# A hybrid streaming encoder on eight cores: mask before finish, a search shared otherwise between two engines, out-projection products inside the attention's tail

## The chip, the cores and the metric

The kernel runs on all 8 cores of one Trainium2 chip; each core computes its own rows of the prompt, with no exchange between cores. The metric is device time in microseconds of the slowest core. In a core TensorE multiplies, VectorE and ScalarE do elementwise work, GpSimd (POOL in the profile) helps them, and SyncE issues most DMAs. Each engine runs its own instruction list in order and waits on semaphores.

## What is computed

Two layers of an encoder for a prompt of 1024 rows and a sample of 64 new rows with caches. Cut to what matters:

```python
for layer in range(DEPTH):                       # DEPTH = 2
    xp, xs = rmsnorm(hp, norm_mix[layer]), rmsnorm(hs, norm_mix[layer])
    if layer % 2 == 0:
        # one projection: aq, ak, av, iq, ik, iw, bq, bk, bv
        # A: score[t,s] = sum_h iw[t,h] * relu(iq[t,h] . ik[s]); keep the 256 best keys
        #    of each row (topk), softmax attention over them, 8 heads, 2 kv heads
        # B: band attention over own chunk and 8 before, 8 heads, plus rel_bias[h, k - q]
        #    logits = q . k * HEAD_DIM ** -0.5 + bias
        mix = concat([out_a, out_b]) @ w_out_even
    else:
        # C: sliding window of 128, 16 heads, 2 kv heads, with sinks in the softmax
        mix = band(q, k, v) @ w_out_odd
    h = h + mix
    h = h + (silu(rmsnorm(h) @ w_gate) * (rmsnorm(h) @ w_up)) @ w_ffn_out
```

## The kernel before, in words

**Tiles.** A core owns a tile of 128 rows (OWN, slot 7) and also computes the tile before it (HALO, slot 6; on core 0 this holds the sample). Layer 0 projects eight slots. A projection unit is one group of columns for one slot: layer 0 has 26 units (ikv 0 to 7, iq 8 and 9, bk 10 to 15, bv 16 to 21, bq 22 and 23, aq 24 and 25), layer 1 has six (ckv, cq0, cq1, each OWN then HALO). Unit by unit, ScalarE squares, VectorE sums (`sums`), GpSimd makes the factors (`rstd`), VectorE scales and rotates (`finish`), TensorE turns the result (`turn`, two units later) and ScalarE copies the turned queries or keys (`turned_out`), or VectorE blends them with a cache.

**Weights** come in chunks of up to 2048 columns into a ring of four. ScalarE rounds a chunk to the high half (line 405), and the low half (line 410) is shared: GpSimd does `pool_share` columns, VectorE the rest (`split_lo_rest`). All products use high and low halves.

**Scores and search.** In units 12 and 13 TensorE also makes 32 score pieces. The choice of the best keys is a binary search over bits: per bit VectorE counts (line 1410), compares and moves the bound, three items of the list `SEARCH`. The search of the HALO tile has to end before attention step 8, that of the OWN tile before step 12. ScalarE searches the OWN tile's upper 16 bits and its highest low bits by itself (`own_items`), VectorE takes over for the last 8 (`OWN_LATE`). `ITEMS_AFTER` and `OWN_AFTER` say how many items follow each unit, `ITEMS_AT_STEP` how many each attention step; ScalarE does one per step up to step 4 and the rest at step 5.

**Attention, layer 0**: 16 steps of two heads: steps 0 to 3 B OWN, 4 to 7 B HALO, 8 to 11 A HALO, 12 to 15 A OWN. In a step TensorE makes logits (line 768), VectorE masks them (line 1683), ScalarE takes exponentials (line 1099), TensorE turns the probabilities (line 795), ScalarE copies them (line 1113), TensorE multiplies by the values (line 811). At the end of a group of heads VectorE inverts the sums, TensorE spreads them (line 822), VectorE scales, ScalarE and GpSimd make high and low halves of the heads. For B, GpSimd adds band mask and bias ahead of time (`biased`); ScalarE has scaled the biases by 8 once (line 1073). TensorE's logits of step n wait for the mask of step n-1.

**Attention, layer 1**: six steps of four heads: four OWN, then two HALO. Rows shared with the next core are blended by VectorE (`take_columns`, `take_queries`, `take_heads`).

**Out projection**: eight sums m, each of two parts (o_hl[0] and o_hl[1]); one part of the first four sums goes first, as soon as its heads are made, then the others (`out_project`). The FFN follows: 22 units up, 8 sums down.

## Time and profile before

| | us |
|---|---|
| profiled execution | 751.35 |
| its span, core 4 (slowest) | 749.4 |
| fastest core's span (core 1) | 739.9 |
| two timed runs | 754.99 and 813.98, median 784.49 |
| TensorE busy | 695.8, 93% of the span |
| VectorE, ScalarE, GpSimd busy | 503.7, 406.4, 489.9 |

TensorE's busy time is the sum of its products' durations; a product that waits inside counts as busy. By the chain of work that ended last, 76% of the span is TensorE. Layer 0 projects until about 193 us, its attention lasts to 292, the FFN to 513; layer 1 projects to 546, its attention lasts to 582, the out projection to 607.

### The profile page before, as it was taken

The numbers are of one execution on the slowest core, as the hardware profiler recorded it, in microseconds if no ns is written. First come the engines' busy times: TensorE is split into PE (matmuls) and PEld (weight loads), VectorE is DVE, ScalarE is ACT, GpSimd is POOL, SyncE is SP. The second block draws the span as 40 slices with busy tenths as digits, with TensorE's granted clock in tenths as the row PEclk, the third lists the DMA queues.
The fourth block names the chain that finished last, engine by engine and source line by source line (L and its number), as shares of the span: only waits on it lengthen the run. The fifth ranks groups of instructions, "written<-read, shape, count | busy, mean of one in ns | idle before, by whom it ended". The sixth has DMA issues, their size and how long they took to land.

```text
span 749.4 us, 12010 instructions; the slowest of 8 cores (739.9 to 749.4 us)
## 1 busy us (share of the span) xinstructions
PE 695.8 (93%) x4390; PEld 593.4 (79%) x4390; DVE 503.7 (67%) x999; ACT 406.4 (54%) x665; POOL 489.9 (65%) x503
## 2 busy tenths in 40 slices
PE   1988999999898899999999999999867899999998
PEld 1987746888675667888888888888745899999998
DVE  3676387998898951856555564545586479998542
ACT  5732355796595894644444434445368356565441
POOL 2468711607972641668777777877963288999894
PEclk9999999998998999998898899998989999999999
DMA  8945900008101300745444434555433066775572
GB/s 238 284 156 159 308 1 0 30 1 278 66 1 57 113 2 1 245 147 191 176 169 178 155 118 160 187 194 199 165 113 114 1 225 225 251 258 209 196 235 69
DMA packets 21626, 110.09 MB, mean 147 GB/s; under 512 B 2880, under 2 KB 5184, under 8 KB 12480
## 3 DMA queue, kind: packets, MB, share of 16 engines
q1 hardware_dynamic: 19552, 107.69, 42.3%
q10 hardware_dynamic: 2016, 1.64, 0.7%
q8 instruction: 35, 0.57, 0.3%
q14 instruction: 23, 0.19, 0.1%
HBM read 107.02 MB, written 2.29 MB: 146 GB/s over the span
## 4 chain that ended last, share of the span: by engine, by line
PE 76%; DVE 5%; ACT 5%; POOL 3%; issue 3%; DVEq 0%; ACTq 0%; POOLq 0%
PE s_banks L842 15%; PE bank L842 15%; PE s_banks L843 7%; PE bank L843 7%; PE s_banks L691 4%; PE s_banks L693 4%; PE s_banks L692 4%; PE s_banks L768 4%; PE bank L811 3%; PE bank L795 3%; PE bank L670 2%; PE s_banks L841 2%; POOL w_lo L410 2%; ACT PT L1113 1%; ACT w_hi L405 1%
## 5 line engine op out<-in xcount | busy, mean ns | idle before, releaser
L410 POOL TENSOR_TENSOR w_lo<-raw,w_hi 128x320 fp32r<-128x320 f32 (+6 forms) x323 | 346.8, 1102 | 152.5 <-ACT w_hi L405 150.9
L405 ACT ACTIVATE w_hi<-raw 128x2048 fp32r<-128x2048 f32 (+3 forms) x102 | 175.3, 1719 | 162.8 <-PE s_banks L841 71.8
L410 DVE TENSOR_TENSOR w_lo<-raw,w_hi 128x768 fp32r<-128x768 f32 (+5 forms) x93 | 115.1, 1238 | 37.2 <-ACT w_hi L405 37.2
L842 PE MATMUL s_banks<-xg_hl,w_hi 128*128 128x512 f32 (+1 forms) x420 | 135.5, 379 | 1.9 <-DVE x L1723 1.9
L843 PE MATMUL s_banks<-xg_hl,w_lo 128*128 128x256 f32 (+1 forms) x420 | 110.7, 263 | 0.0
L842 PE MATMUL bank<-h_hl,w_hi 128*128 128x512 f32 (+1 forms) x336 | 104.6, 374 | 0.0
L691 PE MATMUL s_banks<-w_hi,act_hi 128*128 128x512 f32 (+1 forms) x192 | 75.5, 393 | 15.7 <-POOL w_lo L410 15.7
L842 PEld LDWEIGHTS s_banks<-xg_hl,w_hi 128*128 128x128 f32 x420 | 81.8, 195 | 10.0 <-issue 2.0
L843 PE MATMUL bank<-h_hl,w_lo 128*128 128x256 f32 (+1 forms) x336 | 87.4, 260 | 0.0
L843 PEld LDWEIGHTS s_banks<-xg_hl,w_lo 128*128 128x128 f32 x420 | 82.6, 197 | 1.2
L692 PE MATMUL s_banks<-w_hi,act_lo 128*128 128x512 f32 (+1 forms) x192 | 72.6, 378 | 0.0
L693 PE MATMUL s_banks<-w_lo,act_hi 128*128 128x512 f32 (+1 forms) x192 | 72.6, 378 | 0.0
L842 PEld LDWEIGHTS bank<-h_hl,w_hi 128*128 128x128 f32 x336 | 63.8, 190 | 7.4
L843 PEld LDWEIGHTS bank<-h_hl,w_lo 128*128 128x128 f32 x336 | 64.5, 192 | 0.4
L842 PE MATMUL bank<-xg_hl,w_hi 128*128 128x512 f32 (+1 forms) x196 | 63.5, 380 | 0.0
L691 PEld LDWEIGHTS s_banks<-w_hi,act_hi 128*128 128x128 f32 x192 | 38.6, 201 | 30.3 <-issue 26.0
L843 PE MATMUL bank<-xg_hl,w_lo 128*128 128x256 f32 (+1 forms) x196 | 51.7, 264 | 0.0
L1410 DVE TENSOR_SCALAR_CACHE_REDUCE flags<-score,ranking 128x896 bf16<-128x896 int16 (+2 forms) x40 | 46.9, 1172 | 1.2
L1247 POOL TENSOR_SCALAR head_rstd<-head_ss,tok_eps 128x8 f32<-128x8 f32 (+2 forms) x24 | 9.5, 397 | 56.4 <-DVE head_ss L1447 55.2
L693 PEld LDWEIGHTS s_banks<-w_lo,act_hi 128*128 128x128 f32 x192 | 38.0, 198 | 5.3
L1113 ACT ACTIVATE PT<-bank 128x512 f32<-128x512 f32 (+1 forms) x68 | 33.3, 564 | 16.3 <-PE bank L795 16.1
L692 PEld LDWEIGHTS s_banks<-w_hi,act_lo 128*128 128x128 f32 x192 | 38.1, 198 | 4.4
(214 smaller groups left out, 1450.3 us busy)
## 6 DMA issues: line engine op xcount, KB each, us to landing
raw<-in_w SPq DMA_DIRECT2D x66, 1024.0 KB, 5.4
raw<-in_w SPq DMA_DIRECT2D x32, 704.0 KB, 4.0
x_stage<-in_x_slots SPq DMA_DIRECT2D x8, 512.0 KB, 8.8
raw<-in_w SPq DMA_DIRECT2D x2, 656.0 KB, 10.7
consts<-in_consts SPq DMA_DIRECT2D x1, 1037.5 KB, 14.1
bias<-in_bias SPq DMA_DIRECT2D x1, 1028.0 KB, 7.5
score<-in_a_mask SPq DMA_DIRECT2D x1, 1024.0 KB, 5.1
kT_b<-in_cache_b_kT SPq DMA_DIRECT2D x1, 1024.0 KB, 10.5
```

Of the source, the lines that this page charges most:

```text
L405: act.activation(w_hi[i % RING][:, 0:w], raw[i % RING][:, 0:w], ACT.Copy).then_inc(hi_made, 1)
L410: return eng.tensor_tensor(w_lo[i % RING][:, c0:c1], raw[i % RING][:, c0:c1], w_hi[i % RING][:, c0:c1].bitcast(F32), ALU.subtract)
L691: pe.matmul(out, x_hi(k), hi, start=(k == 0), stop=False)
L692: pe.matmul(out, x_lo(k), hi, start=False, stop=False)
L693: mm = pe.matmul(out, x_hi(k), lo, start=False, stop=(k == KT - 1))
L768: mm = pe.matmul(dst[:, c:c + w], query(job, pair, r), keys(job, pair, r, c // P, w), start=True, stop=True)
L795: mm = pe.transpose(pt_bank(no)[:, P * m:P * m + P], src, ident[:])
L811: mm = pe.matmul(bank(6)[64 * half:64 * half + 64, P * place_:P * place_ + P], values(job, pair, half, b), PT[:, c:c + P], start=(b == 0), ...
L842: pe.matmul(out[:, 0:2 * n], hi, x_hl[:, :, 0:n], start=first, stop=False)
L843: return pe.matmul(out[:, 0:n], lo, x_hl[:, 0, 0:n], start=False, stop=False)
L1113: act.activation(PT[:, c:c + w], pt_bank(no)[:, 0:w], ACT.Copy).then_inc(s.pt_out, 1)
L1410: ins = dve.tensor_scalar(flags, src, b_, None, ALU.is_ge, ALU.add, accum_out=at_least[:, ts])
```

## The change

Eight edits, in the order of the diff: the HALO unit of cq1 and its attention steps stand between the two halves of the OWN heads in layer 1 (a third group of heads); the score pieces start at unit 11; ScalarE makes ten low bits of the OWN search (`OWN_LATE` 6), and the items are spread otherwise; for four chunks of layer 1 GpSimd's share is 3/8; biases are left unscaled and the B queries are scaled by 1/8 instead; in layer 0 the logits of step 0 are masked before units 24 and 25 are finished; `early_products` puts one part of sums 0 to 3 of the out projection into the last attention steps; the columns, queries and heads of layer 1 are blended in another order, and an exponential of one column in FFN 0 loads that table.

```diff
-         [(0, OWN), (0, HALO), (1, OWN), (1, HALO), (2, OWN), (2, HALO)]]
+         [(0, OWN), (0, HALO), (1, OWN), (1, HALO), (2, HALO), (2, OWN)]]
-FIRST_PIECE_UNIT = 12
+FIRST_PIECE_UNIT = 11
-OWN_LATE = 8
+OWN_LATE = 6
-ITEMS_AFTER = {12: 4, 13: 4, 14: 6, 15: 3, **{u: 10 for u in range(16, 22)}, 22: 3, 23: 3, 24: 3}
-ITEMS_AT_STEP = [1, 5, 6, 6, 5, 5, 5, 5] + [6] * 4
+ITEMS_AFTER = {11: 4, 12: 4, 13: 6, 14: 6, 15: 3, **{u: 10 for u in range(16, 22)}, 22: 3, 23: 3, 24: 3}
+ITEMS_AT_STEP = [0, 5, 5, 5, 4, 3, 5, 5] + [5] * 4
-OWN_AFTER = {13: 1, 14: 1, 15: 1, **{u: 2 for u in range(16, 22)}, 18: 3, 20: 3, 22: 1, 23: 2}
+OWN_AFTER = {12: 1, 13: 1, 14: 2, 15: 2, **{u: 2 for u in range(16, 22)}, 22: 1, 23: 1, 24: 1, 25: 1}
-PLANS = [..., Plan([Job("C", 0), Job("C", 1)], 2, 3)]
+PLANS = [..., Plan([Job("C", 0, 0), Job("C", 1), Job("C", 0, 1)], 2, 3)]
...
+            if PROJ[1] + 3 <= i < OUT[1] + 1:
+                return CHUNKS[i] * 3 // 8
-                part = pool_share(i) // (2 if i >= UP[1] or i < 2 else 4)
+                part = pool_share(i) // (2 if i >= UP[1] or i < 2 or PROJ[1] + 3 <= i < OUT[1] + 1 else 4)
-            return bank(7 if u >= len(UNITS[layer]) - LATE else 3)
+            return bank(7 if u >= len(UNITS[layer]) - LATE - 1 + layer else 3)
-            sp.wait_ge(unit_mm, last_unit(0, 3) + 1)
+            sp.wait_ge(unit_mm, last_unit(0, 3) - 1)
             sp.dma_start(bias[:], a["bias"]).then_inc(bias_in, 16)
...
+            def part_product(layer, m, half):
+                i, n, early = OUT[layer] + m // 2, (N0, N1)[layer], 1 - layer
+                for k in range(4):
+                    c = P * (KT * (m % 2) + 4 * half + k)
+                    mm = wide_product(bank(m % 4), n, w_hi[i % RING][:, c:c + P], w_lo[i % RING][:, c:c + P],
+                                      o_hl[half][:, k, :, N0 - n:N0], half == early and k == 0, half != early and k == 3)
+                return mm
+            def early_products(layer, rows):
+                if 0 in rows:
+                    pe.wait_ge(asem[layer].logit, (4 if layer else 2) * len(PLANS[layer].steps))
+                    pe.wait_ge(heads_kept if layer else asem[0].o_lo, 2)
+                for m in rows:
+                    if m % 2 == 0:
+                        wait_split(pe, OUT[layer] + m // 2)
+                    part_product(layer, m, 1 - layer)
...
                     if n == layer:
-                        pe.wait_ge(tr_out, count_units(turned, layer, len(UNITS[layer]) - 1 - LATE))
+                        pe.wait_ge(tr_out, count_units(turned, layer, len(UNITS[layer]) - 2 + layer - LATE))
...
+                    if n == n_steps + plan.pv_lag - 2:
+                        early_products(layer, range(1))
+                    if n == n_steps + plan.pv_lag - 1:
+                        early_products(layer, range(1, 4))
...
-                heads_made = heads_kept if layer else s.o_lo
-                pe.wait_ge(heads_made, (2, 3)[layer])
-                for m in range(4):
-                    if m % 2 == 0:
-                        wait_split(pe, OUT[layer] + m // 2)
-                    part(m, early)
-                pe.wait_ge(heads_made, 4)
+                pe.wait_ge(heads_kept if layer else s.o_lo, 4)
...
-                    if layer == 0 and u == n_units - LATE - 1:
-                        act.wait_ge(bias_in, 32)
-                        act.activation(bias[:], bias[:], ACT.Copy, scale=HD ** 0.5).then_inc(bias_made, 1)
...
-                    if n < LATE:
+                    if n < LATE and (layer or n):
                         store(layer, len(UNITS[layer]) - LATE + n)
                         turned_out(layer, len(UNITS[layer]) - LATE + n)
...
                     if n < n_steps:
                         exps(n)
+                    if n == 0 and layer == 0:
+                        store(0, len(UNITS[0]) - LATE)
+                        turned_out(0, len(UNITS[0]) - LATE)
...
                 h_hi(FUNITS - 1)
+                if layer == 0:
+                    act.activation(own_side[:, 0:1], computed[:, 0:1], ACT.Exp)
...
-                    if layer == 0 and u == len(UNITS[0]) - 1:
+                    if layer == 0 and u == len(UNITS[0]) - LATE:
                         biased(PLANS[0])(0)
...
+                dve.wait_ge(asem[1].o_lo, (1, 2, 4)[g])       # take_heads(g), after each group of heads
...
                 if layer:
                     token_mean(4, 4, SLOTS)
                     token_factors(4, SLOTS)
-                    take_columns()
...
-                    early = u and (opens_pair or u == n_units - 1 or layer == 0 and len(pieces_in(u)))
+                    early = u and (opens_pair or layer and u == n_units - 1 or layer == 0 and len(pieces_in(u)))
...
                     sums(layer, u)
+                    if layer == 0 and u == n_units - 1:
+                        mask_logits(0, 0)
                     if u and not early:
                         finish(layer, u - 1)
...
+                    blend(layer, u - 2)
-                    if layer and u in (1, 2, 4, 5):
+                    if layer and u in (1, 2, 4):
                         split_lo_rest(dve, PROJ[1] + 3 + u if u < 3 else OUT[1] + u - 4)
+                    if layer and u == 3:
+                        take_columns()
...
-                    if layer and n == LATE - 1:
-                        take_queries(len(UNITS[1]) - 1)
+                    if layer and n == 0:
+                        take_queries(len(UNITS[1]) - 2)
+                        split_lo_rest(dve, OUT[1] + 1)
...
+            dve.tensor_scalar(column_gain[:, 1:2], column_gain[:, 1:2], HD ** -0.5, None, ALU.mult)
```

## Rows read from the trace of the kernel before

**Rows 1.** Busy time by stretches: PE, PEld, DVE, ACT, POOL, granted clock, DMA.

```profile
228.00:235.00 7.00, 6.85 (x35) 4.92 (x36) 6.79 (x18) 1.93 (x5) 2.31 (x3) 0.53 0.32 111
240.00:265.00 25.00, 22.87 (x198) 15.56 (x199) 24.36 (x44) 20.70 (x39) 11.65 (x9) 1.00 0.23 85
330.00:420.00 90.00, 90.00 (x480) 79.42 (x479) 56.55 (x96) 38.34 (x46) 69.91 (x73) 0.89 0.48 172
586.00:590.00 4.00, 4.00 (x21) 4.00 (x20) 0.00 (x0) 0.00 (x0) 0.00 (x0) 0.60 0.01 4
```

**Rows 2.** Timeline of VectorE, 190 to 200: start, duration, instruction, idle before.

```profile
190.17 0.70 DVE L1494 TENSOR_TENSOR bank<-bank,head_rstd 128x512 f32<-128x512 f32 x1
...
193.38 0.69 DVE L1447 TENSOR_REDUCE head_ss<-p_sq 128x8 f32<-128x512 f32 x1 [0.40 <-ACT p_sq L979]
...
196.85 0.69 DVE L1494 TENSOR_TENSOR bank<-bank,head_rstd 128x512 f32<-128x512 f32 x1
...
199.70 0.81 DVE L1683 CUSTOM_DVE_ANT_0 L<-s_banks,added 128x640 f32<-128x640 f32 x1
```

**Rows 3.** Timelines of TensorE and ScalarE, 193 to 215.

```profile
193.98 1.25 PE L768 MATMUL s_banks<-kT_b,qT_b 64*128 64x512 f32 x6 [0.83 <-ACT qT_b L1005]
...
202.12 0.85 ACT L1099 ACTIVATE L<-L,neg_max 128x640 f32<-128x640 f32 x1
...
210.20 1.34 ACT L1113 ACTIVATE PT<-bank 128x512 f32<-128x512 f32 x3
...
214.84 1.34 ACT L1113 ACTIVATE PT<-bank 128x512 f32<-128x512 f32 x3
```

**Rows 4.** Timeline of VectorE, 227 to 264.

```profile
227.27 0.81 DVE L1683 CUSTOM_DVE_ANT_0 L<-s_banks,added 128x640 f32<-128x640 f32 x1
...
228.94 1.28 DVE L1410 TENSOR_SCALAR_CACHE_REDUCE flags<-score,ranking 128x1024 bf16<-128x1024 f32 x1
...
230.76 1.28 DVE L1410 TENSOR_SCALAR_CACHE_REDUCE flags<-score,ranking 128x1024 bf16<-128x1024 f32 x1
...
237.55 1.09 DVE L1683 CUSTOM_DVE_ANT_0 L_index<-s_banks,score 128x896 f32<-128x896 f32 x1 [1.81 <-PE s_banks L768]
...
256.60 1.08 DVE L1683 CUSTOM_DVE_ANT_0 L_index<-s_banks,score 128x896 f32<-128x896 f32 x1
...
263.05 1.23 DVE L1683 CUSTOM_DVE_ANT_0 L_index<-s_banks,score 128x1024 f32<-128x1024 f32 x1
```

**Rows 5.** Timeline of TensorE, 228 to 290.

```profile
228.15 3.24 PE L768 MATMUL s_banks<-kT_b,qT_b 64*128 64x512 f32 x8 [3.59 <-DVE neg_max L1683]
...
252.04 1.78 PE L768 MATMUL s_banks<-kT_a,qT_a 64*128 64x512 f32 x8
...
264.33 3.13 PE L768 MATMUL s_banks<-kT_a,qT_a 64*128 64x512 f32 x8
...
289.56 0.63 PE L822 MATMUL bank<-consts,inv 128*128 128x128 f32 x4 [0.84 <-ACT PT L1113]
```

**Rows 6.** TensorE's waits from 515 us on: in total, times, longest.

```profile
PE bank L660 <- DVE p_out L1517: 2.9, 1, 2.9
...
PE bank L691 <- POOL w_lo L410: 2.3, 1, 2.3
```

**Rows 7.** Timelines of GpSimd and ScalarE, layer 1's projection and first exponentials.

```profile
526.98 4.10 POOL L410 TENSOR_TENSOR w_lo<-raw,w_hi 128x320 fp32r<-128x320 f32 x4
...
533.70 3.34 POOL L410 TENSOR_TENSOR w_lo<-raw,w_hi 128x320 fp32r<-128x320 f32 x4
...
551.63 1.28 ACT L1089 ACT_TABLE_LOAD   x1
...
557.16 0.50 ACT L1089 ACTIVATE L<-L,neg_max 128x256 f32<-128x256 f32 x1
```

**Rows 8.** Timelines of TensorE and VectorE at layer 1's out projection.

```profile
585.46 0.39 PE L842 MATMUL s_banks<-o_hl,w_hi 128*128 128x320 f32 x1 [3.12 <-issue]
...
592.57 0.32 DVE L1721 TENSOR_TENSOR x<-x,s_banks 128x160 f32<-128x160 f32 x1 [6.62 <-PE s_banks L841]
```

More of the change, by code:

```diff
@@ L144, with __init__ @@
 class Job:
-    def __init__(self, kind, t):
-        self.kind, self.t = kind, t
-        self.heads = 16 if kind == "C" and t == 0 else 8
+    def __init__(self, kind, t, half=0):
+        self.kind, self.t, self.half = kind, t, half
+        self.heads = 8
         self.group = 4 if kind == "C" else 2
@@ L716, in pairs_of @@
             def pairs_of(job, i):
-                return [(2 * i + m, 2 * (i % 2) + m, (m, 2 + m)) for m in range(2)] if job.kind == "C" else [(i, i, (0, 1))]
+                if job.kind != "C":
+                    return [(i, i, (0, 1))]
+                return [(4 * job.half + 2 * i + m, 2 * i + m, (m, 2 + m)) for m in range(2)]
             def query(job, pair, r):
```

117 lines of the change are left out of this document (58 added, 59 removed).

## The prediction

> **What bounds the kernel now.** I read the spans of the cores first (core 4 is the slowest, 749.4 us; one execution takes 751.35 us), then TensorE's waits, then the timelines of the two attention stages, where nearly all of these waits are; outside them and the first 64 us TensorE works almost without a pause, and nothing of the change shortens its products. The reader should see four things.
>
> One: in the band steps of layer 0 (steps 0 to 7) ScalarE and VectorE are both full. ScalarE's copies of probabilities of one step start at 210.20 and those of the next at 214.84 [rows 3]: a period of 4.64 us, with exponentials, copies and one bit of the own tile's search back to back. Later VectorE is the bound: 24.36 of 25 us busy [rows 1].
>
> Two: VectorE masks the logits of step 6 only at 227.27, after the last items of the halo tile's search [rows 4]; TensorE waits 3.59 us for it [rows 5] and then works seven microseconds at a granted clock of 0.53 on average, that is mostly at 1.2 GHz [rows 1].
>
> Three: at the start of layer 1's attention there are waits of 2.3 and 2.9 us [rows 6].
>
> Four: before the out projection of layer 1 TensorE waits 3.12 us, starts at 585.46, and its first sum reaches VectorE at 592.57 [rows 8]; from 586 on it is granted 0.60 for a while [rows 1].
>
> **Layer 0, start of the attention.** ScalarE's scaling of the biases goes. I cost it at nothing: it ran in unit 23, ahead of squares that had to wait for TensorE anyway. The biases load two units earlier, under projection products. TensorE's first logits no longer wait for the halo's query: the 0.83 us before 193.98 go [rows 3]. But VectorE now masks step 0 before it finishes unit 24. Before, it finished unit 24 from 190.17 on, while it would otherwise have waited for the sums of unit 25 at 193.38 [rows 2]. Now it idles there, and then has in a row: sums to 194.1, two masks of 0.81 less overlap (1.5) to 195.6, finish of unit 24 (2.8, by 196.85 to 199.70) to 198.4, finish of unit 25 to 201.1. So step 1 is masked at 201.1 against 199.70 [rows 2], 1.4 us late. The transposes of unit 24 stand behind the first logits on TensorE and wait for that finish: logits end at about 194.5, the transposes start at 198.4, a new wait of 3.9 us. It is longer than the 3.59 us after which the clock fell [rows 1, 5], so I expect half clock here as well. Behind the waiting transposes are the logits of step 1, the transposes of step 0's probabilities and of unit 25, some 3.5 us of work; half clock adds 1.7 us. ScalarE's exponentials of step 1, at 202.12 before [rows 3], then come at about 205.4, 3.3 us late (1.6 without the clock).
>
> From there to step 6 ScalarE's work is the same: six search items lie in the attention before and after, since the two added bits go into the projection. It took 24.35 us from 202.12 to its copies of step 5 done (five periods of 4.64 and the first group's output). So the exponentials of step 6 could start at 229.7. VectorE has six items fewer up to there (28 to 22), two bits, 1.82 us each at most, by two counts at 228.94 and 230.76 [rows 4]. It masks step 6 at about 226.5 and is not what step 6 waits for.
>
> **Layer 0, steps 6 to 12.** The long wait and its half clock go. VectorE then masks step 7 at about 231.2 and is the bound again. From step 6's mask to step 12's it took 35.8 us (227.27 to 263.05) [rows 4]. Two bits of the own search go to ScalarE, 3.6 us; the wait of 1.81 us at 237.55 [rows 4] was behind the half clock. That makes 30.4, so step 12 could be masked from 256.9 on. But the five last search items now all stand in step 10, so step 11's mask comes at about 254.7 (256.60 before) [rows 4], and the logits of step 12, which need its first half, at 255.7. TensorE's own work in such a step is three groups like the 1.78 us of logits [rows 5], 5.4 us, so the logits of step 13 start at 261.1, against 264.33, where they also took 3.13 us because they waited inside [rows 5]: 1.0 us more gained. ScalarE limits this to 3.9. Ahead of step 12's logits TensorE now waits about 2.8 us. Waits of 3.6 and 3.1 us are followed by half clock [rows 1], the one of 2.3 [rows 6] is not, so 2.8 is open. I take it that the clock falls, for half as long as in [rows 1]: 1.7 us; the bounds are nothing and 3.5.
>
> **Layer 0, tail.** One row of early products fills the 0.84 us wait before the last inverses [rows 5]: -0.8. The rest only changes place. Layer 0 in all: -3.9 + 1.7 - 0.8 = -3.0 us, between -5.5 and +1.
>
> The score pieces and search items that move one unit earlier cost nothing: the two units with pieces keep their form, TensorE is the bound there, and VectorE had idle time before unit 11. Without that cover the six items would cost 3.5 us.
>
> **Layer 1, projection.** GpSimd's four parts of a low half took 3.34 us from 533.70 on, and TensorE waited 2.3 us for them [rows 6, 7]. With 768 instead of 1280 columns in two parts they take 2.0 us, and as the chunk before shrinks too, they start some 3 us sooner: that wait goes. VectorE gets 1280 columns, 1.6 us by the 1.28 of 1024 [rows 4], and takes the shared columns in unit 3 instead of at the start, while TensorE works. Its chain at the end (query blend, mask of step 0) comes 2.6 us sooner: the 2.3, and a little since the blend no longer stands behind a low half. The next wait of 2.9 us for unit 5 [rows 6] stays, with its half clock.
>
> GpSimd took 4.10 us for the same four parts at 526.98 and 3.34 at 533.70 [rows 7]; beside VectorE it is slower by 0.76. The Trainium skill (SBUF — State Buffer, section SBUF: two separate sides) has a rule that speaks against this edit: a VectorE instruction with two SBUF inputs and a GpSimd one hold a shared port pair by turns, so a share moved over is added and not overlapped. Going by that rule, the two splits take 3.6 us in a row and still end before TensorE needs them.
>
> The table load of 1.28 us ahead of the first exponentials goes [rows 7]; it moves under the FFN, where ScalarE has room. VectorE however does the queries' blend and one low half (some 1.4 us) before step 1's mask. So ScalarE's exponentials of step 1, at 557.16 before [rows 7], come at about 554.1: -3.1, bounds -1 (a price of VectorE's two items, if they are held up) and -4. From there ScalarE is the bound to the last step.
>
> **Layer 1, tail.** With the halo heads in the middle, row 0 of early products fits before the last inverses and costs 0.5 us net with the split heads. Rows 1 to 3 follow the last value products, 3.0 us (a row takes 1.0: five rows from 585.46 to 592.57 [rows 8] are 7.1, and 2.1 of this I put down to half clock). The chain scale, high half, low half, blend takes 3.4 us beside them (3.1 before, from 582.34 to 585.46, on half as many heads at a time). Then one late row: the first sum is there 4.5 us after the last value products, against 10.2 before (592.57 less 582.34): -5.7. Layer 1 in all: -3.1 + 0.5 - 5.7 = -8.3 us, between -4 and -10.
>
> **Sum.** 751.35 - 3.0 - 8.3 = 740.0 us. This stands on the profiled execution's own time. The two runs shown took 754.99 and 813.98; their median of 784.49 lies between them, and only the lower is a run like the profiled one. I forecast for runs of that kind, 740, or 743.7 from 754.99.
>
> **Rivals.** (a) The forecast, -7 to -15 us (736 to 744, up to 747 by the longer run), chance 0.60. (b) Layer 0 brings nothing: the new wait of 3.9 us and its half clock last seven microseconds, ScalarE's chain carries 5 us into step 6, and VectorE's relief is eaten. Only layer 1 is left, perhaps cut by VectorE's larger share: 743 to 748, taking 745. For it: ScalarE is full in [rows 3]. Against: ScalarE has no search items after step 5, and so catches up. Chance 0.18. (c) More than 15 us: the clock doesn't fall at the new waits, and with 2.6 us of layer 1's first wait gone it stays up there too, some 3 us more: 751.35 - 5.5 - 10 - 3 = 733. For it: after the 2.3 us wait of [rows 6] it stayed up. Chance 0.17. (d) Slower than before: TensorE was granted 0.89 from 330 to 420 us, under a full load [rows 1]. If with shorter pauses ahead this level spreads to the other FFN stretches, each microsecond costs 0.11; from 103 us more it eats the 11.3, over 200 us it costs 22 and gives 762. Against: nothing in the change touches the FFNs. Chance 0.05.
>
> A measurement of this kernel can tell about 2% from no change, 15 us. Over 2% faster takes (c) and the low edge of (a): 0.23. Over 2% slower is the far end of (d): 0.03. The rest, 0.74, is within 2%. The range reaches from (c) at 733 to 751, over (b) and the 3.6 us by which a plain run is longer.
>
> **What would show it.** Right: step 1's exponentials about 3 us later than before and a new TensorE wait near 194.5; no wait of 3.59 before step 7's logits; a wait near 253 to 256; no 2.3 us wait in layer 1's projection; no table load at the first exponentials; out projection of layer 1 with under 1 us of wait and no half clock. Wrong: if layer 1's first sum comes less than 5 us sooner, counted from the stage's start, or if layer 0's attention is not shorter, the sum falls.

## The result and the profile after

The changed kernel takes 751.07 us (median of all 36 runs) against 754.01 us (all 35 runs of the kernel before). In some executions of either kernel the cores of a die are granted less clock and the time is longer; the ratios here leave these out. The ratio is 0.9962, 95% interval 0.9944 to 0.998, or 2.9 us less. The forecast was 740.0 us, 11.3 us less; the range ended at 751. The profiled execution took 751.89 us. In it core 6 is the slowest; I compare core 4 with core 4, whose span went from 749.4 to 746.2 us.

Medians over the eight cores' traces, in us, place the difference:

| | before | after |
|---|---|---|
| first mask of layer 0's attention | 193.4 | 191.6 |
| first product of layer 0's FFN | 316.6 | 321.5 |
| first product of layer 1's projection | 508.9 | 515.4 |
| from there to the first product of layer 1's FFN | 94.8 | 85.9 |

Layer 1 gives 8.9 us (forecast 8.3). Layer 0 loses 4.9 us up to its FFN, where 3.0 were to be gained. The FFN between the second and third row takes 193.9 us instead of 192.3. That is 3.3 to 3.5 us more on cores 6 and 7 and 0.2 less on core 4; the change does not touch it and no run tells the cause. On the chip of most later runs it takes 187.5 us in the changed kernel and in b_best1 alike.

The stretches of core 4 after, columns as in [rows 1]:

```profile
198.00:204.00 6.00, 5.86 (x24) 4.06 (x24) 5.28 (x11) 2.42 (x6) 5.72 (x7) 0.55 0.00 0
230.00:237.00 7.00, 7.00 (x37) 5.36 (x37) 6.75 (x18) 2.18 (x5) 2.73 (x4) 0.55 0.40 140
240.00:265.00 25.00, 19.62 (x170) 13.60 (x168) 23.42 (x38) 19.44 (x35) 15.05 (x9) 0.93 0.22 75
263.00:270.00 7.00, 7.00 (x39) 3.93 (x40) 3.87 (x8) 2.13 (x4) 0.05 (x1) 0.62 0.32 131
586.00:590.00 4.00, 3.86 (x30) 3.67 (x30) 1.02 (x3) 0.07 (x1) 1.29 (x1) 1.00 0.00 0
```

From 586 on the clock is whole, where it was 0.60 in [rows 1]. But the stretch behind step 7's logits is still at half clock (0.55), and two new ones have appeared, at 198 and at 263. In 240 to 265 TensorE is busy 19.62 us, not 22.87.

TensorE's timeline of core 4 after, at the places of [rows 3, 5, 6, 8] (start, duration, instruction, idle before):

```profile
192.11 1.36 PE L795 MATMUL s_banks<-kT_b,qT_b 64*128 64x512 f32 x8
197.84 1.11 PE L666 MATMUL bank<-consts,p_out 128*128 128x128 f32 x4 [4.38 <-DVE p_out L1534]
...
229.81 3.09 PE L795 MATMUL s_banks<-kT_b,qT_b 64*128 64x512 f32 x8 [1.93 <-DVE neg_max L1643]
...
262.99 4.79 PE L795 MATMUL s_banks<-kT_a,qT_a 64*128 64x512 f32 x8 [3.90 <-DVE neg_max L1643]
...
271.42 1.99 PE L795 MATMUL s_banks<-kT_a,qT_a 64*128 64x512 f32 x8
...
558.04 0.74 PE L666 MATMUL bank<-consts,p_out 128*128 128x128 f32 x4 [3.60 <-DVE qT_c L1565]
...
581.88 0.39 PE L873 MATMUL s_banks<-o_hl,w_hi 128*128 128x320 f32 x1
```

The 4.38 us at unit 24's transposes is the wait that was forecast at 3.9. The 3.59 us of step 7 has shrunk to 1.93 us, not gone. Before step 12's logits stand 3.90 us (forecast 2.8). In the kernel before, TensorE's row at this place was:

```profile
257.74 2.99 PE L768 MATMUL s_banks<-kT_a,qT_a 64*128 64x512 f32 x8 [0.51 <-DVE neg_max L1683]
```

So core 4 is 1.7 us later than before at step 7's logits, 5.3 us at step 12's (262.99 against 257.74) and 7.1 us at step 13's (271.42 against 264.33 [rows 5]). The 2.3 us wait of [rows 6] is gone; the 3.12 us of [rows 8] is gone as well.

VectorE after, the masks of steps 0 and 1, then from step 5 to step 11 (compare [rows 4]), and beside it GpSimd:

```profile
193.49 0.82 DVE L1643 CUSTOM_DVE_ANT_0 L<-s_banks,added 128x640 f32<-128x640 f32 x1 [0.39 <-PE s_banks L795]
...
201.43 0.82 DVE L1643 CUSTOM_DVE_ANT_0 L<-s_banks,added 128x640 f32<-128x640 f32 x1 [0.53 <-PE s_banks L795]
...
219.94 0.82 DVE L1643 CUSTOM_DVE_ANT_0 L<-s_banks,added 128x640 f32<-128x640 f32 x1
...
223.59 0.69 DVE L1712 TENSOR_TENSOR y<-y,bank 128x512 f32<-128x512 f32 x1 [2.07 <-ACT y L1131]
224.19 2.02 DVE L1450 TENSOR_TENSOR_SCAN mask_cum<-flags 128x896 f32<-128x896 bf16 x1
226.25 1.15 DVE L1452 SCALAR_TENSOR_TENSOR mask_cum<-mask_cum,ranking,score 128x896 f32<-128x896 f32 x1
227.43 1.57 DVE L1454 TENSOR_SCALAR score<-mask_cum,ranking 128x896 f32<-128x896 f32 x1
228.93 0.81 DVE L1643 CUSTOM_DVE_ANT_0 L<-s_banks,added 128x640 f32<-128x640 f32 x1
...
251.23 1.09 DVE L1643 CUSTOM_DVE_ANT_0 L_index<-s_banks,score 128x896 f32<-128x896 f32 x1
...
253.50 1.32 DVE L1448 TENSOR_SCALAR flags<-score,ranking 128x1024 bf16<-128x1024 f32 x1
254.86 3.24 DVE L1450 TENSOR_TENSOR_SCAN mask_cum<-flags 128x1024 f32<-128x1024 bf16 x1
258.14 2.12 DVE L1452 SCALAR_TENSOR_TENSOR mask_cum<-mask_cum,ranking,score 128x1024 f32<-128x1024 f32 x1
260.29 1.64 DVE L1454 TENSOR_SCALAR score<-mask_cum,ranking 128x1024 f32<-128x1024 f32 x1
261.85 1.08 DVE L1643 CUSTOM_DVE_ANT_0 L_index<-s_banks,score 128x896 f32<-128x896 f32 x1
```

```profile
253.01 8.37 POOL L410 TENSOR_TENSOR w_lo<-raw,w_hi 128x512 fp32r<-128x512 f32 x4 [1.58 <-ACT w_hi L405]
```

The last three items of the halo's search (scan, choose, mask) stand between the masks of steps 5 and 6. Ahead of them in VectorE's list stands the scaling of the heads (`y`), and there VectorE idles 2.07 us for a copy by ScalarE. The items of step 10 last from 253.25, when step 10's second mask is done, to 261.85: 8.6 us, where 6.0 were forecast. GpSimd splits a chunk in just that time, in 8.37 us.

ScalarE after, the exponentials of steps 1 and 6, and of step 1 in layer 1; below it the first sum of layer 1's out projection at VectorE (compare [rows 7, 8]):

```profile
205.61 0.85 ACT L1111 ACTIVATE L<-L,neg_max 128x640 f32<-128x640 f32 x1
...
229.84 0.83 ACT L1111 ACTIVATE L<-L,neg_max 128x640 f32<-128x640 f32 x1
...
559.31 0.50 ACT L1101 ACTIVATE L<-L,neg_max 128x256 f32<-128x256 f32 x1
```

```profile
589.43 0.32 DVE L1750 TENSOR_TENSOR x<-x,s_banks 128x160 f32<-128x160 f32 x1 [1.47 <-PE s_banks L872]
```

### The profile page after: what moved, and what is told of

Read it like the earlier page. It is cut to its first block and busy times, and to the rows that moved or that the text cites. A ratio compares the mean times of both kernels' runs of the same rounds, so it can differ in the third digit from the quotient of the medians.

```text
span 750.1 us, 12006 instructions; the slowest of 8 cores (733.8 to 750.1 us)
## 1 busy us (share of the span) xinstructions
PE 698.2 (93%) x4390; PEld 594.7 (79%) x4390; DVE 505.5 (67%) x992; ACT 408.7 (54%) x673; POOL 489.7 (65%) x495
## 3 DMA queue, kind: packets, MB, share of 16 engines
q10 hardware_dynamic: 2016, 1.64, 0.7%
## 5 line engine op out<-in xcount | busy, mean ns | idle before, releaser
L410 POOL TENSOR_TENSOR w_lo<-raw,w_hi 128x320 fp32r<-128x320 f32 (+7 forms) x315 | 339.2, 1104 | 149.2 <-ACT w_hi L405 147.1
L410 DVE TENSOR_TENSOR w_lo<-raw,w_hi 128x768 fp32r<-128x768 f32 (+6 forms) x93 | 118.5, 1274 | 36.8 <-ACT w_hi L405 36.8
L873 PE MATMUL bank<-h_hl,w_hi 128*128 128x512 f32 (+1 forms) x336 | 107.5, 382 | 0.0
L873 PEld LDWEIGHTS bank<-h_hl,w_hi 128*128 128x128 f32 x336 | 66.0, 197 | 7.1
L874 PEld LDWEIGHTS bank<-h_hl,w_lo 128*128 128x128 f32 x336 | 66.9, 199 | 0.4
L1362 POOL TENSOR_TENSOR h_hl<-f_h,h_hl 128x256 fp32r<-128x256 f32 (+1 forms) x44 | 45.7, 1040 | 0.0
L1427 DVE TENSOR_SCALAR_CACHE_REDUCE flags<-score,ranking 128x896 bf16<-128x896 int16 (+2 forms) x38 | 44.3, 1166 | 1.2
## 6 DMA issues: line engine op xcount, KB each, us to landing
raw<-in_w SPq DMA_DIRECT2D x2, 656.0 KB, 10.3
```

The costliest lines, as they stand in the source:

```text
L410: return eng.tensor_tensor(w_lo[i % RING][:, c0:c1], raw[i % RING][:, c0:c1], w_hi[i % RING][:, c0:c1].bitcast(F32), ALU.subtract)
L873: pe.matmul(out[:, 0:2 * n], hi, x_hl[:, :, 0:n], start=first, stop=False)
L874: return pe.matmul(out[:, 0:n], lo, x_hl[:, 0, 0:n], start=False, stop=False)
L1362: pool.tensor_tensor(h_hl[:, u, 1, 0:n], f_h[:, u % 2, 0:n], h_hl[:, u, 0, 0:n].bitcast(F32), ALU.subtract).then_inc(h_lo_made, 1)
L1427: ins = dve.tensor_scalar(flags, src, b_, None, ALU.is_ge, ALU.add, accum_out=at_least[:, ts])
```

## The experiments

Unless said otherwise a kernel differs from the changed one by the edit shown. Two lengths are read from each trace, as medians over its cores: layer 0's attention and out projection, from the first mask to the FFN's first product (123.4 us before, 130.2 after), and layer 1's projection and attention with its out projection (94.8 before, 86.4 after, in the run of the changed kernel beside the experiments). Where step 0 is masked ahead of the end of unit 24, the first mask comes 3.0 us sooner (190.2 against 193.2), so that 3.0 us go off the length before two forms of the start are compared.

The first four ran on a chip with a lower granted clock (0.95 on cores 0 to 3 and 0.91 on the others, against 0.98 in b_after_again). Of it only cores 0 to 3 are read, for lengths and waits as well, and the mean of their spans stands for the whole time; it was 753.5 us for the kernel before. The changed kernel was not run on that chip, so its lengths of 130.2 and 86.4 us come from another one. How far this can mislead shows in layer 1: a1, a2 and a4 leave it as it is, and it takes 86.9, 86.4 and 87.4 us in them. The runs b_order_as_before, b_fill_start, c_shares_as_before and c_no_preload are one execution each.

**a1: the start as before.** VectorE finishes unit 24, then masks step 0; ScalarE stores first.

```diff
-                    if layer == 0 and u == n_units - 1:
-                        mask_logits(0, 0)
-                    if n == 0 and layer == 0:
-                        store(0, len(UNITS[0]) - LATE)
-                        turned_out(0, len(UNITS[0]) - LATE)
```

> The changed kernel with only the start of layer 0's attention as it was: VectorE finishes unit 24 before the sums of unit 25 and masks step 0 after them, ScalarE stores unit 24 before the exponentials of step 0. Theory (the reorder costs what it cost at the start): no TensorE wait of 4.4 us before unit 24's transposes at 197.84 and no half clock from 198 to 204; exponentials of step 1 near 202.1 (205.61 in the changed kernel), those of step 6 near 226.4 (229.84), since ScalarE is the bound between (22.74 of 23 us busy from 205 to 228); the whole 3 to 3.5 us shorter, a ratio of about 0.992 to the kernel before. Rival (VectorE's items take over before step 6): the exponentials of step 1 come 3.5 us sooner, the mask of step 6 stays within 1 us of 228.93, and the ratio stays at 0.996.

The wait of 4.4 us goes (1.1 stays) and step 1's exponentials follow 7.8 us after the first mask instead of 12 us. But the first mask is 3 us later, so 126.2 us are 129.2 in the changed kernel's count, against 130.2: 1.0 us, neither theory's number. The mean span is 747.7 us, 0.992 of the kernel before, which is the theory's ratio. If the changed kernel's 0.995 to 0.996 holds on this chip too, that is 2 to 3 us. Length and span do not agree; d_start_reordered takes the question up again on another chip.

**a2: three items of the finals in step 11.**

```diff
-ITEMS_AT_STEP = [0, 5, 5, 5, 4, 3, 5, 5] + [5] * 4
+ITEMS_AT_STEP = [0, 5, 5, 5, 4, 3, 5, 5] + [4] * 4
```

> The changed kernel with four own items in each of steps 6 to 11 instead of five, so that the last five final items stand in step 11 and not in step 10. Theory (the gathering of six finals in step 10 makes the wait of 3.9 us before the logits of step 12 and its half clock): the mask of step 11 comes near 254 (261.85 in the changed kernel), the wait of 3.90 us before the logits of step 12 goes below 1 us, and the following step keeps its 3 us; the whole 2 to 4 us shorter, ratio 0.991 to 0.994. Rival (the finals only carry the wait along): they stand behind the mask of step 11, the logits of step 13 or the mask of step 12 wait 4 us or more instead, half clock follows there, and the out projection starts within 1 us of the changed kernel's 323.83.

123.5 us, 6.7 less. TensorE's wait before step 12's logits has gone, and the one ahead of the next is 0.38 us. Its mean span is 745.4 us. On core 1, TensorE (start, duration, idle before):

```profile
263.14 3.12 PE L795 MATMUL s_banks<-kT_a,qT_a 64*128 64x512 f32 x8 [0.38 <-DVE neg_max L1643]
```

The theory holds, and the gain is above its 2 to 4 us. The finals stand before step 12's mask instead, as they did before the change, and nothing waits there for as long.

**a4: the split out of the finals' way.** The items stay in step 10.

```diff
-            k = {8: 0, 9: 1, 12: 2, 13: 3}.get(n, -1)
+            k = {8: 0, 11: 1, 12: 2, 13: 3}.get(n, -1)
```

> The changed kernel with ScalarE's and GpSimd's split of the second output chunk of layer 0 moved from step 9 to step 11, so that GpSimd does nothing beside VectorE's finals; the items stand in step 10 as in the changed kernel. Theory (the finals were long because GpSimd worked beside them): scan, choose and mask items at 2.3, 1.3 and 0.75 us as in the kernel before instead of 3.24, 2.12 and 1.64; the finals take 6.0 us and not 8.6, the wait before the logits of step 12 is 1 to 1.5 us instead of 3.90 and the clock stays up behind it; 2.5 to 5 us shorter, ratio 0.990 to 0.993. Rival (the length of the finals comes from their own semaphore waits, not from GpSimd): the items keep their durations, the wait stays between 3.5 and 4 us, and the time stays within 1 us of the changed kernel, unless the late split makes the out projection wait.

VectorE's finals on core 1 of this kernel, and TensorE's wait behind them:

```profile
251.14 0.76 DVE L1448 TENSOR_SCALAR flags<-score,ranking 128x1024 bf16<-128x1024 f32 x1
251.93 2.29 DVE L1450 TENSOR_TENSOR_SCAN mask_cum<-flags 128x1024 f32<-128x1024 bf16 x1
254.25 1.28 DVE L1452 SCALAR_TENSOR_TENSOR mask_cum<-mask_cum,ranking,score 128x1024 f32<-128x1024 f32 x1
255.58 0.75 DVE L1454 TENSOR_SCALAR score<-mask_cum,ranking 128x1024 f32<-128x1024 f32 x1
256.25 1.08 DVE L1643 CUSTOM_DVE_ANT_0 L_index<-s_banks,score 128x896 f32<-128x896 f32 x1
```

```profile
257.39 2.99 PE L795 MATMUL s_banks<-kT_a,qT_a 64*128 64x512 f32 x8 [1.18 <-DVE neg_max L1643]
```

From 250.89 to 256.25 the items take 5.36 us instead of 8.60, and the wait is 1.18 us instead of 3.90. The length is 124.3 us, 5.9 less, nearly as much as a2 gets (mean span 746.7 us). So the finals in step 10 would have been almost free; what made them dear is GpSimd at work beside them.

**a3: no rows in the tails.** The four early rows go back behind the last step of both attention stages.

```diff
-                    if n == n_steps + plan.pv_lag - 2:
-                        early_products(layer, range(1))
-                    if n == n_steps + plan.pv_lag - 1:
-                        early_products(layer, range(1, 4))
+                early_products(layer, range(4))
```

> The changed kernel without products in the tails: the four early rows of the out projection stand again behind the last step of both attention stages. Theory (the tail gives 5 us in layer 1 and less than 1 us in layer 0): the first x residual of layer 1's out projection comes 4.5 to 5.5 us later counted from the start of that stage, with a TensorE wait near 3 us and half clock behind it; layer 0 grows by 0 to 1 us; the whole 5 to 6 us longer, ratio 1.003 to 1.004. Rival (the order of halo and own groups and the shares make the gain of layer 1, not the rows): layer 1 grows by less than 2 us and the ratio stays under 1.0.

Layer 0: 131.5 us, 1.3 more. Layer 1: 87.3 us, 0.9 more than the 86.4 beside the later runs, and no more than a4 has on this chip. The rival is right for layer 1: the rows' place is worth 1 us at most, not 5. The mean span of 753.5 us is that of the kernel before.

**b_after_again: the changed kernel beside the next three.**

> The changed kernel as it is, on the same chip as the three beside it, as their reference. Expected: a ratio of 0.996 to the kernel before, as on record; the wait of 4.4 us before the transposes of unit 24, the wait of 3.90 us before the logits of step 12, and 128 to 131 us from the mask of step 0 to the first x residual wait of layer 0's FFN start, as in the first trace of it.

740.56 us, ratio 0.9951 (0.9939 to 0.9963); 130.2 and 86.4 us, the reference for what follows.

**b_order_as_before: layer 1's groups own, own, halo.**

```diff
-         [... (2, HALO), (2, OWN)]]
+         [... (2, OWN), (2, HALO)]]
-Plan([Job("C", 0, 0), Job("C", 1), Job("C", 0, 1)], 2, 3)
+Plan([Job("C", 0, 0), Job("C", 0, 1), Job("C", 1)], 2, 3)
```

with `take_heads` as before and the four rows behind the last step.

> The changed kernel with layer 1's groups in their old order: own, own, halo, the halo's heads and unit last, and the four early rows behind the last step. Theory (the halo group between the own groups makes the gain in the tail; without early rows in the tails the gain had stayed whole): from the start of layer 1's projection to the start of its FFN 4.5 to 6.5 us more than the 85.5 to 88.7 us of the changed kernel, with TensorE's wait of 3.1 us before the out projection back and half clock behind it. Rival (the shares and the table load make the gain, not the order): less than 1.5 us more and no wait of 3 us there.

Layer 1 takes 93.8 us, 7.4 more than 86.4. TensorE at the out projection, core 4:

```profile
579.71 0.39 PE L869 MATMUL s_banks<-o_hl,w_hi 128*128 128x320 f32 x1 [3.12 <-issue]
```

The wait of 3.12 us is back. Less the 0.9 us of a3, the order itself gives 6.5 us or somewhat more, most of layer 1's gain.

**b_fill_start: products in the 4.4 us wait.**

```diff
+                    if n == 0 and layer == 0:
+                        pe.wait_ge(tr_out, count_units(turned, 0, len(UNITS[0]) - LATE) - 1)
+                        for c in range(7):
+                            pe.matmul(bank(7), query(plan.jobs[0], 0, slice(0, 64)),
+                                      keys(plan.jobs[0], 0, slice(0, 64), 0, 512), start=True, stop=True)
```

> The changed kernel with seven products of 512 columns into the bank that unit 24's transposes overwrite, in the wait of 4.4 us before them; they change no output. Theory (half clock follows the wait because TensorE idles): the products fill 3.7 to 4 us, the granted clock stays at 1.0 from 198 to 204, the logits of step 1 take 1.4 us instead of 2.51, the exponentials of step 1 come 1.5 to 2 us sooner, but those of step 6 as well only if ScalarE is the bound in between. Rival (the clock falls for another reason): the logits of step 1 still take 2.5 us and the exponentials of step 1 stay where they are.

The stretch 195 to 204 of core 4, first this kernel, then the changed one beside it (columns as in [rows 1]):

```profile
195.00:204.00 9.00, 8.31 (x71) 5.79 (x69) 8.29 (x20) 8.21 (x19) 7.59 (x9) 1.00 0.00 0
```

```profile
195.00:204.00 9.00, 7.99 (x48) 5.44 (x50) 7.96 (x18) 5.36 (x12) 7.32 (x8) 0.72 0.00 0
```

The clock stays up, and step 1's logits take 1.36 us instead of 2.51. They start 1.1 us later, 7.87 us after step 0's and not 6.78, because the filling lasts longer than the wait did; so step 1's exponentials come only 0.7 us sooner on core 4. The FFN starts at 318.5 instead of 320.1 us (medians), and counted from the first mask that is 1.4 us less. The half clock follows the idleness of TensorE, as supposed, and costs about 1.4 us here; the forecast counted 1.7 us for it at this place. The run took 738.63 us.

**b_best1: both repairs and the halo's items moved ahead.** The edit of a1, and

```diff
-ITEMS_AT_STEP = [0, 5, 5, 5, 4, 3, 5, 5] + [5] * 4
+ITEMS_AT_STEP = [1, 5, 5, 5, 5, 1, 5, 5] + [4] * 4
```

> The changed kernel with the start of layer 0's attention as before, four own items in steps 6 to 11, and one item moved ahead in the halo's search so that only its choose and mask items, not the scan, stand between the masks of steps 5 and 6. If the two costs found one by one (2.5 us at the start, 6.5 us at the finals) add up: layer 0's attention 9 us shorter than in the changed kernel, ratio near 0.986. The item moved ahead: the mask of step 6 comes 2 us sooner, the wait of 1.93 us before the logits of step 7 goes with its half clock, another 2 to 3 us, ratio near 0.983. Rival (the costs overlap, since ScalarE limits steps 0 to 6 and catches up anyway): only 6.5 us, ratio near 0.989.

730.6 us, ratio 0.9814 (0.9792 to 0.9836). Layer 0: 117.2 us with the later first mask; its FFN starts at 310.5 instead of 320.1. The wait of 1.93 us before step 7 is gone and the granted clock is 1.00 from 228 to 240 on both cores read (1 and 4). In the trace two items, scan and choose, have moved ahead of step 5's mask, and only the last item is left between the masks of steps 5 and 6 (the expectation took it that choose stays). The same order is shown below for e_one_line.

**c_two_bits_back: the two bits with VectorE again.** From b_best1:

```diff
-OWN_LATE = 6
+OWN_LATE = 8
-ITEMS_AT_STEP = [1, 5, 5, 5, 5, 1, 5, 5] + [4] * 4
+ITEMS_AT_STEP = [1, 5, 5, 5, 5, 1, 6, 6, 5, 5, 5, 4]
```

and ScalarE's items per unit (`OWN_AFTER`) as before the change.

> The best version so far (ratio 0.9814), with the two low bits of the own tile's search given back from ScalarE's share of the projection to VectorE in steps 6 to 11 (items 6, 6, 5, 5, 5, 4; the finals still in step 11). Theory of the forecast (VectorE is the bound from step 6 to 12, a bit costs it 1.8 us): layer 0's attention 3.6 us longer, ratio 0.986. Rival (the bits were hidden, since steps 6 to 11 have slack once the waits are gone): less than 1 us longer, ratio under 0.983.

Ratio 0.9861 (0.9837 to 0.9885), just the theory's number, and yet not its mechanism: the length in the attention is 118.0 us, only 0.7 more, while the first mask is at 195.1 instead of 193.2. TensorE before unit 24's transposes, on core 4, first b_best1, then this kernel:

```profile
191.15 0.66 PE L666 MATMUL bank<-consts,p_out 128*128 128x128 f32 x4 [2.38 <-DVE p_out L1531]
```

```profile
192.31 1.12 PE L666 MATMUL bank<-consts,p_out 128*128 128x128 f32 x4 [3.12 <-DVE p_out L1531]
```

The old arrangement of ScalarE's items makes unit 24 late (which of the moved items does it was not told apart).

**d_two_bits_clean: the bits alone.** As before it, but ScalarE's items stay where b_best1 has them, and only the last two, in units 24 and 25, go.

> The best version with the two low bits of the own search given back to VectorE in steps 6 to 11, and ScalarE's items in the projection as in the best version but for the last two, so that ScalarE is not later in units 22 to 25. Theory of the forecast (VectorE is the bound from step 6 to 12, two bits cost it 3.6 us): layer 0's FFN starts 3 to 4 us later, ratio 0.985 to 0.987. Rival (the run before lost its 3 us in unit 23, where ScalarE had two items instead of one, and in the attention only 0.8): at most 1.2 us, ratio 0.981 to 0.983.

Ratio 0.9826 (0.9803 to 0.9848), FFN at 312.0 instead of 310.5, length 118.3 instead of 117.2. Two bits on VectorE cost 1.0 to 1.5 us, not 3.6. With ScalarE's items in their new places the first mask is at 193.3, as in b_best1, so the lateness of unit 24 in the run before did come from them.

**c_fill_layer1: twenty transposes in layer 1's wait**, into bank 4, from b_best1.

> The best version so far with twenty transposes of the identity into a bank that is free, in TensorE's second wait at the start of layer 1's attention (3.54 us in the changed kernel, 2.2 to 2.6 in the best version), before the transposes of unit 5; they change no output. Theory (half clock follows the wait because TensorE idles): no half clock in the 4 us behind, the transposes of the first probabilities take 1.1 us and not 1.97, 1 to 2 us saved, ratio near 0.979. Rival (filling only moves the transposes of unit 5 back, as on the start of layer 0, where it gave about 1 us in steps 1 to 6 and nothing certain behind): ratio 0.981 to 0.983.

Ratio 0.9825 (0.9806 to 0.9844); layer 1 takes 86.3 us against 86.6. No gain that can be told.

**c_shares_as_before: GpSimd's share at 5/8.**

```diff
-            if PROJ[1] + 3 <= i < OUT[1] + 1:
-                return CHUNKS[i] * 3 // 8
```

> The changed kernel with GpSimd's share of the low halves in layer 1's projection at 5/8 in four parts again. Theory: TensorE's wait of 2.3 us on GpSimd's low half comes back in unit 4 and everything behind it in layer 1 is 1.5 to 2.6 us later, counted from the start of the projection. Rival (the wait has gone because the units were put in another order and the column blend was moved): no wait of more than 1 us there, and less than 0.5 us of difference.

Layer 1 takes 89.9 us, 3.5 more (five cores 89.9 to 90.0, three 87.4 to 87.8), which is above the theory's 1.5 to 2.6, and the wait is there again (core 1):

```profile
529.23 0.50 PE L695 MATMUL bank<-w_hi,xg_hl 128*128 128x512 f32 x1 [2.01 <-POOL w_lo L410]
```

**c_no_preload: no exponential at the end of the FFN.**

> The changed kernel without the exponential of one column at the end of layer 0's FFN. Theory: the table load of 1.28 us stands again ahead of the first exponentials of layer 1, which end 1.3 us later, and the waits of 3.5 us before the transposes of unit 5 stay as they are, since ScalarE is not what they wait for; of the 1.3 us 0.5 to 1.3 reach the start of the FFN. Rival (hidden behind TensorE's wait): the exponentials of step 1 and the start of the FFN stay where they are.

Layer 1 takes 86.6 us, 0.1 more, and TensorE's waits are as they were (1.96 and 3.54 us). The 1.28 us of the table load was hidden behind a TensorE wait: the rival.

**d_start_reordered, d_finals_step10, d_scan_in_step5: each cause put back alone into b_best1.** The first is the changed kernel with the one line of b_best1 on the items; the second has `[5] * 4` at the end of that line; the third has the halo's items as `[0, 5, 5, 5, 4, 3, ...]`.

> The best version (ratio 0.9814) with the changed kernel's start of layer 0's attention: step 0 masked before unit 24 is finished, ScalarE's exponentials ahead of its store. If the reorder costs what the changed kernel's trace shows (exponentials of step 1 some 3 us late, ScalarE the bound behind them): layer 0's FFN starts 2 to 4 us later than the 310.5 us of the best version, ratio 0.984 to 0.987. Rival (the first steps catch up before step 6): less than 1 us, ratio at most 0.983.

Ratio 0.9809 (0.9784 to 0.9834), FFN at 309.8 us: not slower at all. The rival holds: masking step 0 first brings the first mask 2.8 us sooner (190.4 against 193.2) and loses 2.5 us in the steps behind.

> The best version with five own items again in steps 6 to 10, so that the finals stand in step 10. If the finals' place costs 6.5 us by itself: layer 0's FFN starts 5.5 to 7 us later, ratio near 0.990, with a TensorE wait of 3.5 to 4 us before the logits of step 12. Rival (the cost came from the late start): less than 3 us, ratio at most 0.985.

Ratio 0.988 (0.986 to 0.9901), FFN at 316.1, 5.6 us later. The finals' place costs this much by itself. On core 4 the wait is the same as in the changed kernel:

```profile
256.41 3.94 PE L795 MATMUL s_banks<-kT_a,qT_a 64*128 64x512 f32 x7 [3.90 <-DVE neg_max L1640]
```

> The best version with the halo's items as in the changed kernel (0, 5, 5, 5, 4, 3), so that scan, choose and mask stand between the masks of steps 5 and 6. If moving the scan ahead removed the wait of 1.93 us before step 7's logits and its half clock: the wait is back, layer 0's FFN starts 2 to 3 us later, ratio 0.984 to 0.985. Rival (only the two repairs count): less than 1 us.

Ratio 0.9841 (0.9814 to 0.9868), FFN at 313.0, 2.5 us later, and the wait of 1.93 us is back.

**e_one_line and e_reordered_filled.** The first is d_start_reordered again, in more runs: the changed kernel with one line altered.

```diff
-ITEMS_AT_STEP = [0, 5, 5, 5, 4, 3, 5, 5] + [5] * 4
+ITEMS_AT_STEP = [1, 5, 5, 5, 5, 1, 5, 5] + [4] * 4
```

> The kernel of d_start_reordered again, which differs from the changed kernel in one line (items per step 1, 5, 5, 5, 5, 1, 5, 5, 4, 4, 4, 4), for a narrower interval and beside the filled one. If the two places of the items are all that was lost: ratio 0.981, as before. Rival (0.9809 was a lucky session and the reordered start costs 1 to 2 us): 0.983 to 0.985.

Ratio 0.980 (0.9771 to 0.9828). The waits of TensorE in layer 0's attention on core 4, in total, times, longest; first the changed kernel, then this one:

```profile
PE s_banks L795 <- DVE neg_max L1643: 5.8, 2, 3.9
PE bank L666 <- DVE p_out L1534: 4.4, 1, 4.4
```

```profile
PE bank L666 <- DVE p_out L1534: 4.4, 1, 4.4
...
PE s_banks L795 <- DVE neg_max L1643: 0.8, 2, 0.4
```

The 4.4 us of the start stay and cost nothing that can be measured. The 5.8 us on VectorE's masks are 0.8, and with their half clock they were worth 10.1 us: the FFN starts at 310.0 instead of 320.1. (Put back one at a time into b_best1, the two places cost 5.6 and 2.5 us.) Between the masks of steps 5 and 6, VectorE on core 4 now has only the heads' scaling, without a wait, and the last item:

```profile
216.88 2.03 DVE L1450 TENSOR_TENSOR_SCAN mask_cum<-flags 128x896 f32<-128x896 bf16 x1
218.94 1.15 DVE L1452 SCALAR_TENSOR_TENSOR mask_cum<-mask_cum,ranking,score 128x896 f32<-128x896 f32 x1
220.01 0.82 DVE L1643 CUSTOM_DVE_ANT_0 L<-s_banks,added 128x640 f32<-128x640 f32 x1
...
221.49 0.68 DVE L1712 TENSOR_TENSOR y<-y,bank 128x512 f32<-128x512 f32 x1
222.09 1.17 DVE L1454 TENSOR_SCALAR score<-mask_cum,ranking 128x896 f32<-128x896 f32 x1
```

> The same kernel with seven products of 512 columns in the wait of 4.38 us before unit 24's transposes. If half clock there still costs what it cost in the changed kernel (1.6 us to the start of layer 0's FFN): ratio 0.979. Rival (with the items moved, ScalarE and VectorE no longer wait for TensorE in the steps behind, so a full clock buys nothing): ratio within 0.001 of e_one_line.

Ratio 0.9799 (0.978 to 0.9818), FFN at 308.6: 1.4 us sooner in the trace, but 1.2 us of that stand already at the first mask (189.4 against 190.6), ahead of the filling. Counted from the mask it gives 0.6 us, and nothing in the whole time: the rival. As e_one_line does it with one line, it is the version I would keep: 2% under the kernel before.

## Why the prediction was wrong, point by point

- **What bounds the kernel.** Held: the attention stages decide, and everything found in layer 0 lies at a wait for VectorE or behind one.
- **Layer 0, start.** Steps held: step 1 masked at 201.43 (forecast 201.1), a wait of 4.38 us (3.9) with half clock (0.55 in 198 to 204), exponentials of step 1 at 205.61 (205.4) and of step 6 at 229.84 (229.7). The start was the forecast's main worry in its rival (b). With the items moved it costs nothing that can be measured (d_start_reordered); in the changed kernel itself it costs 1.0 us by the length of the stage and 2 to 3 by the spans (a1), which was not resolved.
- **"The long wait and its half clock go."** This step failed. VectorE masked step 6 at 228.93, not 226.5; TensorE still waited 1.93 us, and the granted clock was 0.55 from 230 to 237. The forecast counted six items fewer as time gained, but VectorE could not use it. Between the masks of steps 5 and 6 it idled 2.07 us for ScalarE's copy of the heads, and scan, choose and the last item stand behind that copy in its list, so they came late all the same; the last of them also took 1.57 us beside GpSimd, where it took 0.89 in the kernel before. With the start as before VectorE still idles 1.7 to 1.9 us there (d_scan_in_step5, cores 4 and 1), so the late start is not what makes it idle. Scan and choose ahead of step 5's mask fill this time, which is worth 2.5 us (d_scan_in_step5 against b_best1).
- **"Two bits of the own search go to ScalarE, 3.6 us."** Mis-sized: they give 1.0 to 1.5 us (d_two_bits_clean). Steps 6 to 10 took 22.3 us from mask to mask (228.93 to 251.23; 22.6 before) although they have two items fewer. I had read 24.36 of 25 us busy as "VectorE is the bound", but part of that pace is TensorE's at half clock and the logits VectorE waits for. The wait of 1.81 us at 237.55, which the forecast took off with the half clock, stayed with it: 2.02 us before the mask of step 8, at 239.41.
- **"The five last search items now all stand in step 10", 6.0 us, a wait of 2.8 us.** The place was right, the price wrong, and this is the largest miss. The items take 8.6 us and the wait 3.90 us. The durations were taken from the trace of before, where GpSimd was idle beside scan, choose and the last item, and a split ran beside the flags alone, which took 1.40 us there; a4 shows the same items at 5.36 us with GpSimd idle throughout. I had costed GpSimd's slowing for the split moved to VectorE in layer 1 (0.76 us), but not looked at what GpSimd does at the place to which VectorE's items were moved. All in all the place costs 5.6 us, more than the 4.9 us that layer 0 lost. The forecast had here a gain of 1.0 us in step 12's logits and, half clock included, a loss of 1.7.
- **Layer 0, tail.** -0.8 forecast, -1.3 by a3, whose length is compared across two chips.
- **Layer 1.** Sum right: 8.9 us against 8.3, and right by place on core 4. From the stage's first product (513.30 before, 518.74 after) to step 1's exponentials it is 40.6 us instead of 43.9, 3.3 less (3.1 forecast). From the end of the last value products (582.34 before, 584.59 after) to the first sum it is 4.8 us instead of 10.2, 5.4 less (5.7 forecast). The causes that I gave for these are only in part the right ones. The first wait went as forecast (3.5 us when undone, against the 2.3 and a little that I gave it). The wait before unit 5's transposes did not stay at 2.9 us but grew to 3.60. The table load gave nothing, where 1.28 us were counted. The tail's 5.7 us are there, but I gave them to early rows "in the tails"; a3 and b_order_as_before show that the halo group in the middle does it (6.5 us), and the rows' place 0.9 at most. The parts undone one by one (6.5, 0.9, 3.5, 0.1) come to 11.0 us and not 8.9; they overlap, and how was not resolved.
- **Range and chances.** Rival (b), "layer 0 brings nothing", stopped at zero. No rival made layer 0 longer by a wait that the change itself builds, such as items gathered in one step, though the forecast had named that wait.

The Trainium skill (SBUF — State Buffer, section SBUF: two separate sides) says that the port pair which VectorE shares with GpSimd is an exclusive lock, taken by a VectorE instruction in a 2-port mode, or by one with two SBUF inputs against a GpSimd one that reads SBUF, and that the later of the two blocks for the whole of the other. The direction is confirmed: GpSimd's four parts need 4.98 us alone (a4) and 8.37 here, VectorE's items 5.36 and 8.60. Fully in turn, both would take 4.98 + 5.36 = 10.3 us; they took from 253.01 to 261.85, 8.8 us. So most of it is in turn, and some overlaps. The rule alone would have said that the place is dear, which the forecast passed over. In layer 1, where the prediction draws on the same rule, the changed kernel's trace agrees for a small instruction: GpSimd's `cos_g`, begun at 530.79 beside VectorE's split of 1.49 us from 530.68 on, took 1.56 us, against 0.32 for the others. The splits of the two engines hardly met there (GpSimd 2.00 us from 532.59, VectorE 1.55 us from 534.38).

## What to carry to other kernels

When work is moved in time on VectorE, look at GpSimd's timeline at the new place, and not only at the old one for durations: here the same items were 3.2 us longer. Move long items singly between the steps that others wait for; one line that spreads the last five items over two steps, and takes two long items out from between two masks, gave 1.5% of the time on top of the change's own 0.5%. And work taken off an engine is a gain only if what follows in its list can start sooner: here the heads' scaling held up the items behind it. When an edit undone gives the forecast number, check in the trace that it is lost at the place forecast: c_two_bits_back met 0.986 for a reason of its own.

## What was not expected of the hardware

- A wait of only 1.9 us was followed by half clock on most cores and not on core 6 of the same execution. In the changed kernel's run beside the experiments, TensorE's step 7 logits and the stretch around them, first core 4, then core 6:

```profile
226.87 3.24 PE L795 MATMUL s_banks<-kT_b,qT_b 64*128 64x512 f32 x8 [1.93 <-DVE neg_max L1643]
...
227.00:233.00 6.00, 6.00 (x31) 4.46 (x32) 5.79 (x16) 1.64 (x5) 2.79 (x4) 0.53 0.29 89
```

```profile
228.18 2.09 PE L795 MATMUL s_banks<-kT_b,qT_b 64*128 64x512 f32 x8 [1.92 <-DVE neg_max L1643]
...
227.00:233.00 6.00, 4.61 (x39) 3.48 (x39) 5.86 (x15) 3.82 (x10) 4.10 (x4) 1.00 0.27 82
```

  Waits of one length, 0.53 on one core and 1.00 on the other; in the kernel before, 2.3 us [rows 6] had stayed without. What tells them apart was not found.
- A VectorE instruction with one full SBUF operand and a column of one element per partition slows beside GpSimd as well: `score<-mask_cum` took 1.64 us instead of 0.75, and the flags 1.32 instead of 0.76.
- TensorE's idle time of 4.4 us with its half clock at the start of the attention cost nothing that can be measured once the items were moved (d_start_reordered against b_best1), while a wait of 3.9 us later cost 5.6 us. Why the steps behind the first one make it good was not shown.
